# Hyena filter taps in two passes, odd half first, with norm and maxima moved among the spectra

### What is the reference?

```python
def modulation(cond, w, b):
    m = jax.nn.silu(cond) @ w + b
    return jnp.split(m, 6, axis=-1)

def hyena_filters(L, f_w1, f_b1, f_w2, f_b2, f_w3, f_freq):
...
    h = jnp.sin(f_freq[0] * (z @ f_w1 + f_b1))
    h = jnp.sin(f_freq[1] * (h @ f_w2 + f_b2))
    k = (h @ f_w3).astype(jnp.float32).reshape(L, HY_ORDER, 2, HY_WIDTH)
...
    k = k * jnp.exp(-t[:, None, None, None] * deltas)
    kf = k[:, :, 0]
    kb = k[:, :, 1]
    k_circ = jnp.concatenate([kf, jnp.zeros_like(kf[:1]), kb[:0:-1]], axis=0)
    k_circ = k_circ / jnp.sum(jnp.abs(k_circ), axis=0, keepdims=True)
    return jnp.fft.rfft(k_circ, axis=0)

def reference(...):
...
        h = rmsnorm(x, g_mix_pre[l]) * (1.0 + sc_m) + sh_m
        hc = rmsnorm(xc, g_mix_pre[l]) * (1.0 + csc_m) + csh_m
        y, yc = mixer(h, hc, rows, with_ctx_out, w_in[l], w_out[l], ...)
        x = x + gt_m * rmsnorm(y, g_mix_post[l])
        h = rmsnorm(x, g_ffn_pre[l]) * (1.0 + sc_f) + sh_f
        x = x + gt_f * rmsnorm(swiglu(h, ffn_w_gu[l], ffn_w_down[l]), g_ffn_post[l])
```

### What was edited?

The taps are made and windowed in two passes, the eight odd tiles and then the eight even ones. Odd tiles use PSUM banks 0 to 3, even tiles banks 4 to 7. Unit 0, of the odd half, stands before the last two pairs of even tiles on TensorE. The rounded parts and the rests are made per half tile, and all rests on GpSimd (the odd half's go to a buffer of their own). The maxima and the norm, which need both halves, are spread over units 2 to 5, and the mean squares of the input follow behind them on VectorE. The fourth quarter of the modulation weights is requested when unit 5 is done, its sums stand before unit 8; the second piece of the table is requested ahead of the second quarter. Stores of spectra are issued earlier in the order. The repair of the first tap row waits until both halves exist.

```diff
-DVE_SPLIT = (5, 7)
+HALF_PASSES = tuple((x, p) for x in (1, 0) for p in range(RAD // 2))
...
+        def windowed(x, n):
+            return 2 * (HALF_PASSES.index((x, n // 2))) + n % 2 + 1
+        def tap_low(k, x):
+            return eo_lo1[:, k, :] if x else eo_lo[:, k, 0, :]
...  SyncE
             k_raw(0)
+            k_raw(1)
             ada_dma(1)
             ada_dma(2)
-            ada_dma(3)
-            k_raw(1)
...
+            k_raw(3)
+            spectrum_store(0)
             sp.wait_ge(ada_mm, 2)
             x_dma(4)
             x_dma(5)
-            k_raw(3)
-            spectrum_store(0)
+            spectrum_store(1)
             k_raw(4)
-            spectrum_store(1)
+            spectrum_store(2)
+            sp.wait_ge(kjob, len(UNITS) // 2)
+            ada_dma(3)
+            spectrum_store(3)
+            k_raw(5)
             sp.wait_ge(x_sq, 4)
             sp.wait_ge(ada_mm, 4)
             sp.dma_start(xm[:, :, 6 * P:10 * P], A["xt_last"]).then_inc(xt_ld, 16)
-            k_raw(5)
-            spectrum_store(2)
-            spectrum_store(3)
...  GpSimd
+            def tap_rest(x, n):
+                k = TILE[n]
+                pool.wait_ge(e_hi, RAD * (1 - x) + n + 1)
...
+                    pool.wait_ge(k_max, n + 1)
+                pool.tensor_tensor(tap_low(k, x), eo[:, k, x, :], eo_hi[:, k, x, :].bitcast(F32), ALU.subtract).then_inc(e_lo, 1)
+            k_rest(0)
+            for n in range(RAD):
+                tap_rest(1, n)
             k_rest(1)
             k_rest(2)
+            for n in range(4):
+                tap_rest(0, n)
             k_rest(3)
+            for n in range(4, RAD):
+                tap_rest(0, n)
             k_rest(4)
...  VectorE
+            for q in range(5, RAD):
+                window_taps(q)
...
-            for n in range(4):
-                mean_square(n)
+            for t in range(3):
+                larger(t)
             even_out(0)
             spectrum_out(0)
-            for n in range(4, 6):
+            larger(3)
+            larger(4)
+            spectrum_out(1)
+            larger(5)
+            even_out(1)
+            spectrum_out(2)
+            larger(6)
+            larger(7)
+            spectrum_out(3)
+            filter_sums()
+            for n in range(6):
                 mean_square(n)
...
-            spectrum_out(1)
+            even_out(2)
+            spectrum_out(4)
...
-            even_out(1)
-            spectrum_out(2)
-            spectrum_out(3)
+            spectrum_out(5)
             modulate(0, 0)
             modulate(0, 1)
-            even_out(2)
-            spectrum_out(4)
+            even_out(3)
             modulate(1, 0)
-            spectrum_out(5)
+            spectrum_out(6)
             modulate(1, 1)
-            even_out(3)
-            spectrum_out(6)
+            spectrum_out(7)
             normalise_last(0)
             normalise_last(1)
-            spectrum_out(7)
...  TensorE
+            for q in range(1, 6):
+                taps(q)
+            rests = [unit(0)]
+            taps(6)
+            taps(7)
+            rests.append(unit(1))
+            for table_rests, _ in rests:
+                table_rests(False)
+            pe.wait_ge(k_eo, 2 * RAD)
+            pe.wait_ge(sil_ok, 1)
+            mod_sums(0)
+            mod_sums(1)
+            for _, ended in rests:
+                ended()
+            for t in range(3):
+                norm_part(t)
+            unit(2)
+            norm_part(3)
             norm_part(4)
+            unit(3)
             norm_part(5)
-            pe.wait_ge(k_eo, 2 * RAD)
-            first_units()
-            mod_sums(3)
+            unit(4)
+            norm_part(6)
+            norm_part(7)
+            unit(5)
+            mod_sums(2)
             mod_columns(0)
             mod_columns(1)
+            unit(6)
             norm_columns()
-            unit(2)
-            unit(3)
+            unit(7)
             mod_columns(2)
+            mod_sums(3)
+            unit(8)
             mod_columns(3)
-            unit(4)
-            unit(5)
             turn_input(0, 0)
-            unit(6)
+            unit(9)
             turn_input(0, 1)
-            unit(7)
             turn_input(1, 0)
-            unit(8)
+            unit(10)
             turn_input(1, 1)
-            unit(9)
-            unit(10)
+            unit(11)
             pe.wait_ge(x_mod, 2 * KT)
             across(5, rx, range(6, 10))
-            unit(11)
```

More of the change, by code:

```diff
@@ L295, in program @@
         eo_lo = at("eo_lo", P_HY, [RAD, 2, 2 * HY], F32R)
+        eo_lo1 = at("eo_lo1", S_ + 16384, [RAD, 2 * HY], F32R)
         eo_hi = at("eo_hi", 57344, [RAD, 2, 2 * HY], F32R)
@@ L317, in program @@
         w3_lo = at("w3_lo", 20480, [2, 2 * HY], F32R)
-        h_hl = [at("h_hl0", H_ + 30720, [HALF], F32R), at("h_hl1", P_HY + 10240, [HALF], F32R)]
+        h_hl = [at("h_hl0", H_ + 30720, [HALF], F32R), at("h_hl1", S_ + 16384 + 2048 * TILE[-1], [HALF], F32R)]
         w12 = at("w12", H_ + 20480, [2, 64])
@@ L443, in program @@
         lfree = [sem("lfree0"), sem("lfree1")]
-        lhi, llo, ljob, x_r, norm_ok, e_lod = [sem(n) for n in ("lhi", "llo", "ljob", "x_r", "norm_ok", "e_lod")]
+        lhi, llo, ljob, x_r, norm_ok = [sem(n) for n in ("lhi", "llo", "ljob", "x_r", "norm_ok")]
         kraw_ld = [sem("kraw_ld0"), sem("kraw_ld1")]
@@ L660, in _ @@
             spectrum_store(4)
-            sp.wait_ge(x_tp, 2 * KT)
-            sp.dma_start(xin_w[:], x_win.rearrange("(t p) c -> p t c", p=P)).then_inc(xw_ld, 16)
             sp.wait_ge(klo, 6)
@@ L665, in _ @@
             spectrum_store(5)
+            sp.wait_ge(x_tp, 2 * KT)
+            sp.dma_start(xin_w[:], x_win.rearrange("(t p) c -> p t c", p=P)).then_inc(xw_ld, 16)
             spectrum_store(6)
@@ L791, in _ @@
             act.dma_start(hrow[0:1, :], A["hy_bias"].rearrange("a o c -> a (o c)")).then_inc(flt_rows, 16)
[L792 to L795, removed]
             def k_head(n):
@@ L802, in k_head, with filter_head @@
                 act.activation(w_hi[:, n % 2, :], raw[:, n % 2, :], ACT.Copy).then_inc(khi, 1)
[L804 to L809, removed]
+            def filter_head(x, n):
+                k = TILE[n]
+                if x or n:
+                    act.wait_ge(k_eo, windowed(x, n))
+                else:
+                    act.wait_ge(k_fix, 1)
+                act.activation(eo_hi[:, k, x, :], eo[:, k, x, :], ACT.Copy).then_inc(e_hi, 1)
             def mod_rows(ch):
@@ L816, in mod_rows @@
                 act.activation(arow[:, ch % 2, :], ps[:, 6 - 2 * (ch % 2), :], ACT.Copy).then_inc(arow_ok, 1)
[L818 to L827, removed]
-            k_head(1)
[L829 to L833, removed]
+            k_head(0)
+            filter_head(1, 0)
+            filter_head(1, 1)
+            act.wait_ge(cols_ok, 1)
+            act.activation(sil_t[:], colA[:, 0:16], ACT.Tanh, scale=0.5).then_inc(tanh_exp, 1)
+            act.wait_ge(lam_d, 1)
+            act.activation(lam[:, 1, :], lam[:, 0, :], ACT.Exp, scale=-1.0).then_inc(tanh_exp, 1)
+            for n in range(2, RAD):
+                filter_head(1, n)
+            for n in (6, 7, 8):
+                stats_dma(n)
+            for n in range(4):
+                filter_head(0, n)
+            act.wait_ge(k_ps, RAD)
+            k_head(1)
+            for n in range(4, RAD):
+                filter_head(0, n)
             def normalise(n):
@@ L862, in _ @@
             k_head(2)
+            mod_rows(0)
+            mean_square(6)
+            even_copy(1)
+            k_head(3)
+            mod_rows(1)
+            act.wait_ge(x_sq, 1)
+            stats_dma(9)
+            mean_square(7)
+            mean_square(8)
+            k_head(4)
             mod_rows(2)
-            mod_rows(3)
             mean_square(9)
@@ L867, in _ @@
             act.activation(rx[:], rx[:], ACT.Sqrt).then_inc(x_sqrt, 1)
-            even_copy(1)
-            k_head(3)
+            even_copy(2)
+            k_head(5)
+            mod_rows(3)
             act.wait_ge(x_r, 1)
[L871 to L874, removed]
+            for n in range(6):
                 normalise(n)
@@ L877, in _ @@
             input_heads(0, 1)
-            even_copy(2)
-            k_head(5)
+            even_copy(3)
             input_heads(1, 0)
             input_heads(1, 1)
-            even_copy(3)
             def lat_split(fi):
@@ L1180, in input_rests @@
                                        ALU.subtract).then_inc(x_lo, 1)
[L1182 to L1186, removed]
+            def tap_rest(x, n):
+                k = TILE[n]
+                pool.wait_ge(e_hi, RAD * (1 - x) + n + 1)
+                if x:
+                    if n == RAD - 1:
+                        pool.wait_ge(k_ps, RAD)
+                else:
                     pool.wait_ge(k_max, n + 1)
```

(77 more changed lines are left out.)

### What did one profiled run look like?

How to read it: one execution, slowest core, us unless ns; L and a number is a source line. 1 busy time by engine, 2 the same in 40 slices (tenths; PEclk the granted TensorE clock), 3 DMA queues, 4 the chain that set the end, 5 groups by cost and what they waited for, 6 DMA issues and landing times.

```text
span 497.3 us, 6547 instructions; the slowest of 8 cores (491.8 to 497.3 us)
## 1 busy us (share of the span) xinstructions
PE 430.8 (87%) x2452; PEld 340.0 (68%) x2452; DVE 417.9 (84%) x553; ACT 251.4 (51%) x376; POOL 152.9 (31%) x88
## 2 busy tenths in 40 slices
PE   3488799775999999999979899896886699998994
PEld 0334587664896566898868787795775588877773
DVE  3799975997359689799999967998849779999995
ACT  2254545456052998623214123231796667776771
POOL 0069226445065210221000020009154144433641
PEclk9999999797799999999979999999899599999998
DMA  7999769545211020194995995958799979999931
GB/s 186 311 341 340 249 165 290 181 154 163 87 42 44 5 79 2 44 317 179 288 317 187 313 332 187 287 173 255 218 310 323 314 274 309 316 307 339 325 120 42
DMA packets 41802, 108.32 MB, mean 218 GB/s; under 512 B 4891, under 2 KB 12681, under 8 KB 41003
## 3 DMA queue, kind: packets, MB, share of 16 engines
q1 hardware_dynamic: 40513, 104.00, 64.8%
q10 hardware_dynamic: 1258, 3.91, 2.6%
HBM read 103.10 MB, written 4.73 MB: 217 GB/s over the span
## 4 chain that ended last, share of the span: by engine, by line
PE 44%; DVE 33%; DMA 8%; issue 7%; ACT 5%; SPq 1%; POOL 0%; DVEq 0%; ACTq 0%
PE ps L2133 13%; DVE wb_lo L520 13%; PE ps L2136 6%; PE ps L2313 5%; PE ps L2151 4%; PE ps L2178 2%; PE ps L2212 2%; PE ps L2118 2%; DMA spec<-kev 2%; DMA tabs<-in_itab 2%; DVE l_u L1526 2%; DMA lada<-in_ada_late 2%; PE ps L2190 1%; DMA raw<-in_w_in_tiles 1%; DVE xm L1405 1%
## 5 line engine op out<-in xcount | busy, mean ns | idle before, releaser
L520 DVE TENSOR_TENSOR wb_lo<-wb,wb_hi 128x1024 fp32r<-128x1024 f32 (+1 forms) x57 | 91.9, 1668 | 4.1 <-ACT wb_hi L1048 3.9
L520 POOL TENSOR_TENSOR wb_lo<-wb,wb_hi 128x1024 fp32r<-128x1024 f32 (+1 forms) x23 | 57.1, 2485 | 81.2 <-ACT wb_hi L1048 81.2
L1048 ACT ACTIVATE wb_hi<-wb 128x1024 fp32r<-128x1024 f32 (+1 forms) x80 | 73.0, 985 | 7.5 <-PE ps L2313 7.5
L2133 PE MATMUL ps<-ha_hi,w_hi 128*128 128x512 f32 (+3 forms) x176 | 61.3, 362 | 10.3 <-DVE p_xr L1507 5.9
L1165 POOL TENSOR_TENSOR w_lo<-raw,w_hi 128x1024 fp32r<-128x1024 f32 x10 | 26.8, 2679 | 118.5 <-ACT w_hi L892 118.5
L2133 PE MATMUL ps<-ha_lo,w_hi 128*128 128x512 f32 (+3 forms) x176 | 59.6, 353 | 0.0
L2133 PEld LDWEIGHTS ps<-ha_hi,w_hi 128*128 128x128 f32 x176 | 34.7, 197 | 19.9 <-issue 7.9
L2133 PEld LDWEIGHTS ps<-ha_lo,w_hi 128*128 128x128 f32 x176 | 34.8, 198 | 3.1
L2313 PE MATMUL ps<-wb_hi,h2T_hi 128*128 128x512 f32 (+1 forms) x96 | 36.8, 389 | 0.0
L2313 PE MATMUL ps<-wb_hi,h2T_lo 128*128 128x512 f32 (+1 forms) x96 | 36.4, 386 | 0.0
L2136 PE MATMUL ps<-ha_hi,w_lo 128*128 128x512 f32 (+3 forms) x176 | 35.0, 341 | 0.0
(11 more groups left out here) (292 smaller groups left out, 1013.9 us busy)
## 6 DMA issues: line engine op xcount, KB each, us to landing
wb<-in_ffn_w_gu SPq DMA_DIRECT2D x10, 2048.0 KB, 14.3
lada<-in_ada_late SPq DMA_DIRECT2D x32, 512.0 KB, 6.7
raw<-in_w_in_tiles SPq DMA_DIRECT2D x22, 512.0 KB, 6.0
wb<-in_ffn_w_down SPq DMA_DIRECT2D x5, 2048.0 KB, 11.1
ada<-in_ada_first SPq DMA_DIRECT2D x4, 2048.0 KB, 21.1
spec<-kev SPq DMA_DIRECT2D x32, 128.0 KB, 2.6
kf<-spec SPq DMA_DIRECT2D x16, 256.0 KB, 8.7
raw<-in_ktab SPq DMA_DIRECT2D x6, 512.0 KB, 12.0
```

The costliest lines, as they stand in the source:

```text
L520: engine.tensor_tensor(piece(i, p, wb_lo), piece(i, p, wb), piece(i, p, wb_hi).bitcast(F32), ALU.subtract).then_inc(signal, 1)
L1048: act.activation(piece(i, p, wb_hi), piece(i, p, wb), ACT.Copy).then_inc(wp_hi, 1)
L2133: pe.matmul(dst, w_hi[:, b, k * P:(k + 1) * P], x[:, k, a:z], start=k == 0 and n == 0, stop=False)
```

### How fast was the old version?

| What | Value |
|---|---|
| time, median of 2 runs | 504.82 us (501.58 to 508.06) |
| time of the profiled execution | 500.21 us |
| its span, slowest core | 497.3 us (all cores 491.8 to 497.3) |
| mean granted TensorE clock, by core | 0.954 to 0.961 |
| TensorE busy | 430.8 us, 87% |
| VectorE busy | 417.9 us, 84% |
| ScalarE busy | 251.4 us, 51% |
| GpSimd busy | 152.9 us, 31% |
| chain that ended last | PE 44%, DVE 33%, DMA 8%, issue 7%, ACT 5% |

### What was expected?

The prediction took VectorE to set the order from the filter taps to the input's first projections. Low parts 4.6 plus store wait 3.3 minus new waits 2 gave about 6 us gained: 499 us, 490 to 507 in 8 cases of 10.

### Did it help?

Change in run time: +1.8%.

The changed kernel is slower: its ratio to the kernel before is 1.018, 95% interval 1.010 to 1.026, so that a loss is shown and its size is not settled to either side of 2%. The median is 515.78 us (509.52 to 544.83, 11 runs) against 506.52 us (501.11 to 521.0, 10 runs). The ratio leaves out slow executions, most of them with the cores of one die at a lower granted clock, so the medians do not divide to it.

A forecast was written before the change was run, and what follows sets the result against it.

The forecast's parts named there:

- the 2 us for new waits: On VectorE, at the first even half and the last maxima: new waits of some 2 us, set against the gains.
- both places: VectorE waits for TensorE to close both first units at the first even half; the last maxima hold up a unit.
- small steps at no cost: On VectorE, windows, maxima, mean squares and combining steps only change places; no time was set for this.
- Two low parts of 4.6 us: Low parts taken off VectorE and made on GpSimd: 2.52 + 2.06 = 4.6 us less on VectorE's line.
- GpSimd's sum: All low parts on GpSimd in sixteen halves of about 1.3 us: 20.5 us instead of 15.1.
- The wait for a store ahead of the third even half: VectorE's 3.26 us wait at 86.02 us should disappear, as the spectra's stores go out early.
- the gain was expected to: Behind the first and third long projections the order is unchanged, so the gain of about 6 us should last.
- The way named to a slower kernel: Early stores queue behind input loads; four even-half waits of 3.3 us cost 13 us: 510 us; slower by over 2%: 0.07.
- VectorE's line alone: From the filter taps to the input's first projections VectorE sets the order; its line gets about 6 us shorter.

### Why was the prediction wrong?

It forecast 499 us, a gain of 6 us; the kernel lost about 9 (1.8% of 506.52 us).

**The main cause.** The change made VectorE and TensorE wait for each other in turn, and put small steps of VectorE beside a full stream of GpSimd. Undoing one hold of each kind, with the two passes and all else left, brought VectorE's multiply that normalises the last input tiles from 114.4 to 103.9 us, against 103.3 in the kernel before. Moving two norm sums behind the sixth table unit gave 4.7 us of it when done alone, letting GpSimd wait until the first tap row is repaired 4.9 us. With both, executions took 502 to 509 us where those of the changed kernel took 518 to 519 us on the same chip.

**Step that failed: the 2 us for new waits.** The prediction set "some 2 us of new waits" against its gains. From the first maximum to the end of the mean squares VectorE waited 14.8 us on average, in the kernel before 0.2 us. The prediction named both places, the first even half and the last maxima, and priced neither. At the first even half VectorE waited 4.65 us on core 0, as TensorE had to finish its first two units and run two modulation sums after the last window. At the last maxima the order was a ring: TensorE stood 2.95 us until VectorE had taken them, then ran two norm sums and a whole unit, for which VectorE stood 6.62 us (5.2 to 5.4 us on the other cores). TensorE's clock fell behind that pause: in the next 4.45 us the granted clock was 0.62 on core 4, where with the norm sums moved the pause ahead of them was 0.27 us and the clock stayed at 1.00. The kernel before had such a fall too, 0.63 behind a pause of 2.76 us, so a fall of this size is not new with the change. Windows and maxima had filled each other's gaps in the kernel before; with the maxima moved out, the first of them started at 40.7 us, while in the kernel before five of the eight were done by 39.9.

**Step that failed: small steps at no cost.** The prediction said that windows, maxima, mean squares and combining steps "only change places", and had no term for the five small steps that prepare the modulation input and repair the first tap row, nor for what GpSimd's stream does to VectorE. These five took 1.87 us in sum before and 6.51 us on core 0 after (4.3 to 7.1, 5.8 us on average), as they now ran beside GpSimd's low halves. On core 0 this 4.6 us is as much as the change had taken off VectorE, on average 3.9 us. With GpSimd held back they were short again, 2.1 us. VectorE's busy time from the first window to the normalising multiply stayed at 72 us; two more pieces of it nearly cancel, 1.4 us of the last spectrum, which now stands ahead of that multiply, and 2.1 us of a mean square that took 3.33 us beside GpSimd in the kernel before and 1.2 us after.

**What held.** Two low parts of 4.6 us left VectorE. With both holds undone its busy time in the stretch fell by 4.5 us on core 0, which equals the forecast in part by luck, as the last spectrum and the shorter mean square are in it. GpSimd's sum was 20.4 us, forecast 20.5. The wait for a store ahead of the third even half went. Windows and maxima kept their lengths (10.2 and 9.6 us in sum on core 0, before 10.4 and 10.0). And the delay carried through to the end, as the gain was expected to: the third projection started 12.1 us later on core 0.

**The way named to a slower kernel was another.** It had early stores hold every even half. No wait for a store stands on VectorE's line of core 0 in the changed kernel; core 3 has one of 1.90 us, and when that kernel was run again four cores had one of 1.95 to 2.59 us, at the second even half, where on the other cores a result of TensorE's held VectorE for 1.8 us. The stores did hold VectorE, 1.85 and 5.58 us on core 1, once the maxima were taken in one block, so the danger was real and one step behind.

**VectorE's line alone was the wrong ledger.** The prediction summed VectorE's work and waits. From the last norm sums to the last modulation columns, 67.1 to 88.1 us on core 4, TensorE had no gap at all, and VectorE took the modulation up 0.4 us behind those columns, so only what moves TensorE's line helps there. With the mean squares put into VectorE's gap it was done sooner and then stood 5.65 us for the modulation. The multiply even came 3.5 us later, as that order also delayed a store and, behind it, the request for the last piece of the table.

**Left open.** With both holds undone VectorE has 4.6 us less work than in the kernel before and 4.9 us more idle time (means over the cores), so the hoped-for gain was not reached by these moves. The wait at the first even half, 4.2 to 5.1 us, is still there and was not tried by itself, nor was the place of the last modulation quarter: the modulation is taken up at 89.5 us instead of 68.0 (79.3 with both holds undone), with more units ahead of it and fewer behind. Times of single moves are not settled: on a chip where the kernel before took 515 to 528 us, the ratio with GpSimd held back was 0.989 (0.982 to 0.997) and with the mean squares moved 1.011 (0.999 to 1.024).

### What carries over to other kernels?

When steps are put between those of another engine, write both queues side by side and follow each handover there and back: an order in which A waits for B's last piece and B then for A's next whole unit stops both. Here that was 2.95 us on one and 5.2 to 6.6 us on the other, and undoing it gave 4.7 us back. Price a moved step by what runs beside it in its new place. One wait more on a third engine, and two norm sums put one unit later, were worth 10 us of a line whose own work they left as it was.

### What did the runs show of the hardware?

VectorE's small steps whose inputs lie in SBUF were stretched by up to 1.2 us beside GpSimd's 1.3 us subtractions: 0.17 us became 1.21, 0.68 became 1.86. Windows, which read PSUM and one SBUF input, and maxima kept 1.3 us for two and 1.2 us for one beside such subtractions. Where a step met one GpSimd instruction alone, it ended with it or ran its whole length behind it. In the kernel with GpSimd held back the first step began at 28.92 us beside an instruction from 28.58 to 29.88, and ended at 29.91. In the kernel before a mean square that takes 1.2 us began at 53.37 us beside a GpSimd subtraction from 53.27 to 55.62, and took 3.33 us. By the Trainium skill, SBUF — State Buffer, section "Who interferes with whom", GpSimd and VectorE share one pair of ports, and whoever comes second waits for the other's whole instruction; this concerns a VectorE instruction with two SBUF inputs beside a GpSimd instruction that reads SBUF, or one in a two-port mode, and not one with a single SBUF input outside such a mode, nor a reduction. The traces agree, with the numbers above; in which mode the one-input steps ran they do not show.

Behind a pause of 2.95 us, with TensorE busy for the 21 us before it, the granted clock was 0.62 over the next 4.45 us, a mix of the levels of 2.4 and 1.2 GHz: the four norm matmuls took 3.50 us and not the 2.26 us of the kernel with those sums moved. With the heads of unit 5, 2.08 us and not 1.07, that is over 2 us more for the same work. On core 0 the same pause was followed by 0.50 over 4.39 us, and there VectorE stood 6.62 us for the unit and not 5.2 to 5.4.
